# Metering the second feed-forward by credits inside the sample attention, and gating the first write-backs

### What does this kernel compute?

```python
mod = ada_mod(c, w_ada, b_ada)                        # silu(c) @ w_ada + b: 9 vectors of 1024
x = ffn_sublayer(x, mod, 0, norm_ff1, w_ff1_gu, w_ff1_down)      # SwiGLU, d_ff 2816
h = modulate(x, norm_mix, shift, scale)
dq, dk, dv, gq, gk, gv = mixer_projections(h, w_in, q_norm, k_norm)   # + rotary for the sample
o_diff = diff_attn(dq, dk, dv, lam)   # 4 heads, two softmaxes each, RMSNorm over 128
o_gqa  = gqa(gq, gk, gv)              # 8 query heads, 2 kv heads
x = x + gate * concat(o_diff, o_gqa) @ w_out
x = ffn_sublayer(x, mod, 2, norm_ff2, w_ff2_gu, w_ff2_down)
y = rmsnorm(x, final_norm)            # prompt: without cache; sample: 4096 own + 512 cached keys
```

### Which lines change?

While the sample attention runs, each group of seven or eight matmuls of the output projection and of the second feed-forward takes a credit from a pool. 60 credits are there at the outset; the score stream puts one at every fourth key tile and one at a unit's last, unless three lie unused, and 400 when it has ended. A token `FIL` lets one such group at a time ask for a bank. Extra credits are given where a closing step or the value stream would wait for a bank or a buffer that such a group holds. The streams that close a unit get priority 2 in place of 5 (the exponentials have 5). At the start, the float32 loads of blocks 2 and up of the first gate-up weight, and the write-backs of the first six, wait for the shift vector (`mod` 0); the second tile is loaded later; the squares of the first two tiles are summed by TensorE in place of VectorE; the sum for lambda comes behind `mod` 0.

```diff
+            early = kind == "gu0" and idx < NW
             def wb():
-                yield [dma("sp", s_w[kind][idx], dst, [key], [("sw", kind, idx)], nsem("wb", 4), nb // 2)]
+                if early:
+                    yield Get(ev(("mod", 0)))
+                yield [dma("sp", s_w[kind][idx], dst, [key] + ([("MOD", 0)] if early else []), [("sw", kind, idx)], nsem("wb", 4), nb // 2)]
-            gate = [("MOD", 1)] if kind == "gu0" else ...
+            gate = [("MOD", 1) if idx < 2 else ("MOD", 0)] if kind == "gu0" else ...
...
-                if (m, c) in ((1, 3), (0, 1)):
+                if (m, c) in ((1, 3), (0, 7)):
                     put("xgo")
...
+    def stats_pe(xb):
+        b = yield Get("bank")
+        for c in range(8):
+            s = yield Get("SQ")
+            yield [act(SQ[:, s, :], XB[:, xb, c, :], AF.Square, [("X", xb, c)], [("SQ", s)])]
+            yield [mm(PSB[b], ONESF[:, :], SQ[:, s, :], [("SQ", s), "ONESF"], b, start=(c == 0), stop=(c == 7), cost=0.9)]
+            put("SQ", s)
+        put(("stp", xb), b)
...
+    short = [False]
+    def spend():
+        yield Get("cr")
+        if short[0]:
+            put("cr")
...
                 for part in range(2):          # ffn, gate and up
+                    if w == 1:
+                        yield Get("FIL")
+                        yield from spend()
                     b = yield Get("bank")
                     yield [mm(...) for kc in range(8)]
+                    if w == 1:
+                        put("FIL")
...
             for i, (xb, h) in enumerate(parts):    # ffn, down
+                if w == 1:
+                    yield Get("FIL")
+                    yield from spend()
                 b = yield Get("bank")
                 for j0, j1 in ((0, 8), (8, 15), (15, NJ)):
...
+                    if w == 1 and j0:
+                        yield from spend()
                     yield [mm(...) for j in range(j0, j1)]
+                if w == 1:
+                    put("FIL")
...
+    def unblock():
+        while not S.pools["bank"] and len(S.pools["cr"]) < 2:
+            put("cr")
...
             for half in range(2):              # out_proj
+                yield Get("FIL")
+                yield from spend()
                 b = yield Get("bank")
                 yield proj(ws, half, ot, b)
+                put("FIL")
...
+    for _ in range(60):
+        put("cr")
...
+    def credit(k):
+        n = 1 if k == NKT - 1 or k % 4 == 1 else 0
+        while n and len(S.pools["cr"]) < 3:
+            n -= 1
+            put("cr")
...
                     put("Sr", sp)              # att_qk, per key tile
+                    credit(k)
                 put("qa", sl)
+        for _ in range(400):
+            put("cr")
...
         for q in range(4):                     # att_pv
+            if not S.pools["H"]:
+                short[0] = True
+                put("cr")
             ot = yield Get("H")
+            short[0] = False
...
-                S.spawn(fin_d(q, u, ot) if kind == "d" else fin_g(q, u, ot), A_PRIO)
+                S.spawn(fin_d(q, u, ot) if kind == "d" else fin_g(q, u, ot), 2)
```

More of the change, by code:

```diff
@@ L512, in build_nc @@
         put("SQ", i)
-    for nm in ("FFN", "GUL", "DNL", "INL", "NORM", "KV", "ATT", "FIN", "QT", "ACC", "TB", "PU", "PU"):
+    for nm in ("FFN", "GUL", "DNL", "INL", "NORM", "KV", "ATT", "FIN", "QT", "ACC", "TB", "PU", "PU", "FIL"):
         put(nm, 0)
@@ L534, in load_block @@
             cast_done.add((kind, idx))
+            early = kind == "gu0" and idx < NW
             def wb():
-                yield [dma("sp", s_w[kind][idx], dst, [key], [("sw", kind, idx)], nsem("wb", 4), nb // 2)]
+                if early:
+                    yield Get(ev(("mod", 0)))
+                yield [dma("sp", s_w[kind][idx], dst, [key] + ([("MOD", 0)] if early else []), [("sw", kind, idx)], nsem("wb", 4), nb // 2)]
                 setf(("wb", kind, idx))
-            gate = [("MOD", 1)] if kind == "gu0" else [("HID", 10)] if kind == "dn0" else []
+            gate = [("MOD", 1) if idx < 2 else ("MOD", 0)] if kind == "gu0" else [("HID", 10)] if kind == "dn0" else []
             return dma("pool", dst, f_w[kind][idx], gate, [key], "%s%dc" % (ring, slot), nb), wb
@@ L547, in loader @@
                 if kind == "gu0":
-                    yield Get(ev(("mod", 1)))
+                    yield Get(ev(("mod", 1 if i < 2 else 0)))
                 if kind == "dn0":
@@ L569, in setup @@
         yield [dma("sp", CB.rearrange("p g d -> p (g d)"), cvec.rearrange("a d -> (a d)").partition_broadcast(128), [], ["FIN"], "c0", 1 << 20)]
+        yield [act(CB.rearrange("p g d -> p (g d)"), CB.rearrange("p g d -> p (g d)"), AF.Silu, ["FIN"], ["FIN"], n=2048)]
+        setf("CB")
         yield [dma("sp", BADA[:, :], b_ada[:, :], [], ["BADA"], "c1", 36864)]
@@ L578, in setup @@
         yield [("dve", (lambda e: e.memset(VGS[:, :], 1.0)), [], VGK, 0.4, None)]
-        yield [act(CB.rearrange("p g d -> p (g d)"), CB.rearrange("p g d -> p (g d)"), AF.Silu, ["FIN"], ["FIN"], n=2048)]
-        setf("CB")
+        yield Get(ev(("mod", 0)))
         yield [tt(LJ[:, :, :], LPB[:, :, :].rearrange("p (a b) d -> p a b d", b=2)[:, :, 0, :],
@@ L645, in stats, with norm @@
         S.spawn(run(), prio)
-    def norm(xb, i, g, h):
-        yield Get(("st", xb))
-        yield Get("NORM")
+    def stats_pe(xb):
         b = yield Get("bank")
-        yield [mm(PSB[b], ONESF[:, :], NS[:, xb, :], [("NS", xb), "ONESF"], b, cost=0.9)]
+        for c in range(8):
[4 more added lines that the diff above has]
+        put(("stp", xb), b)
+    def norm(xb, i, g, h, pe=False):
+        if pe:
+            b = yield Get(("stp", xb))
+            yield Get("NORM")
+        else:
+            yield Get(("st", xb))
+            yield Get("NORM")
+            b = yield Get("bank")
+            yield [mm(PSB[b], ONESF[:, :], NS[:, xb, :], [("NS", xb), "ONESF"], b, cost=0.9)]
         for o in rstd_ops(b, 1.0 / D, RSTD[:, :], ["RSTD"]):
@@ L898, in tile_pair @@
             yield load_x(xb, xs[idx], None, "x%d" % xb)
-            stats(xb, None, prio)
+            S.spawn(stats_pe(xb), prio)
         q, dq = spawn_ffn_loaders(0, prio)
@@ L903, in tile_pair @@
             hs.append(h)
-            yield from norm(xb, 0, 1, h)
+            yield from norm(xb, 0, 1, h, True)
         yield Get("FFN")
@@ L963, in fin_diff @@
         yield [act(FT2[:, 0:n], OE[:, 0:n], AF.Square, ["OE"], ["FT2"], n=n)]
+        if not pu:
+            unblock()
         b = yield Get("bank")
```

### What does the profiler show before the change?

The page is one execution under the profiler, slowest core; times in us unless marked ns, Lnnn a source line. Parts: engine busy times, 40 slices in busy tenths (PEclk is TensorE's granted clock), DMA queues, the critical chain, the costliest instruction groups (busy, mean ns, idle before and its releaser), DMA issues.

```text
span 3946.2 us, 51478 instructions; the slowest of 8 cores (3928.2 to 3946.2 us)
## 1 busy us (share of the span) xinstructions
PE 3505.6 (89%) x15812; PEld 1523.4 (39%) x15812; DVE 2322.3 (59%) x3013; ACT 2048.4 (52%) x2608; POOL 99.9 (3%) x183
## 2 busy tenths in 40 slices
PE   1996899998869698998999999899989999899988
PEld 0442344443334344444334444333423433334433
DVE  5665774543554755565755676655567655655643
ACT  2213323334443434443576766677776667777631
POOL 0000000001010000000000000000000000000000
PEclk9998899999989799999999999999999999999989
DMA  8787776666536267565523423422233313332232
GB/s 215 174 208 203 210 259 186 197 210 168 166 110 187 77 179 213 176 206 198 165 88 112 136 81 115 152 92 79 90 115 133 106 63 105 133 104 86 89 124 95
DMA packets 134842, 572.79 MB, mean 145 GB/s; under 512 B 16848, under 2 KB 22480, under 8 KB 129744
## 3 DMA queue, kind: packets, MB, share of 16 engines
q1 hardware_dynamic: 118304, 491.56, 37.6%
q0 software_dynamic: 16272, 77.93, 9.2%
HBM read 540.40 MB, written 90.51 MB: 160 GB/s over the span
## 4 chain that ended last, share of the span: by engine, by line
PE 65%; ACT 15%; DVE 9%; issue 6%; DMA 4%; ACTq 0%; DVEq 0%; SPq 0%; POOL 0%; POOLq 0%
PE PSA L464 65%; ACT PT L467 10%; ACT L467 2%; DVE RG L470 1%; DVE MT L473 1%; DVE XB L473 1%; ACT HB L467 1%; DVE FIN L477 1%; DVE FIN L484 1%; DMA DR<-w_dn 1%; DVE PT L473 1%; DMA PT<-w_ada 1%; DVE NS L470 1%; ACT FIN L467 1%; DMA s_vd<-RG 1%
## 5 line engine op out<-in xcount | busy, mean ns | idle before, releaser
L464 PE MATMUL PSA<-HB,WR 128*128 128x512 bf16 x6800 | 1577.4, 388 | 143.1 <-ACT HB L467 58.4
L467 ACT ACTIVATE PT<-PSA 128x1024 bf16<-128x1024 f32 x1184 | 1151.5, 1021 | 344.3 <-PE PSA L464 324.0
L464 PEld LDWEIGHTS PSA<-HB,WR 128*128 128x128 bf16 x6800 | 669.9, 99 | 1025.9 <-issue 290.4
L464 PE MATMUL PSA<-QTS,RG 128*128 128x512 bf16 (+1 forms) x2432 | 659.4, 375 | 74.5 <-ACT PT L467 70.8
L464 PE MATMUL PSA<-PT,RG 128*128 128x512 bf16 (+1 forms) x2368 | 648.4, 381 | 28.8 <-DVE FIN L477 22.8
L464 PE MATMUL PSA<-HID,DR 128*128 128x512 bf16 x2640 | 590.8, 380 | 17.3 <-DMA DR<-w_dn 13.9
L467 ACT ACTIVATE TH<-PSA 128x512 f32<-128x512 f32 x352 | 209.6, 596 | 576.5 <-PE PSA L464 566.9
L473 DVE SCALAR_TENSOR_TENSOR TH<-TH,PSA 128x512 f32<-128x512 f32 x352 | 241.3, 686 | 343.4 <-ACT TH L467 339.6
L464 PEld LDWEIGHTS PSA<-HID,DR 128*128 128x128 bf16 x2640 | 258.0, 98 | 333.5 <-issue 26.1
L464 PEld LDWEIGHTS PSA<-QTS,RG 128*128 128x128 bf16 (+1 forms) x2432 | 195.1, 97 | 467.8 <-issue 333.6
L467 ACT ACTIVATE SQ<-XB 128x512 f32<-128x512 f32 x224 | 139.5, 627 | 431.0 <-DVE XB L473 392.6
(11 more groups left out here) (89 smaller groups left out, 1655.9 us busy)
## 6 DMA issues: line engine op xcount, KB each, us to landing
WR<-s_gu SPq DMA_DIRECT2D x308, 512.0 KB, 4.1
DR<-s_dn SPq DMA_DIRECT2D x112, 704.0 KB, 4.6
RG<-s_kt SPq DMA_DIRECT2D x64, 576.0 KB, 4.1
WR<-s_in SPq DMA_DIRECT2D x65, 512.0 KB, 5.6
RG<-s_vg SPq DMA_DIRECT2D x32, 864.0 KB, 6.4
PT<-w_ada SPq DMA_DIRECT2D x48, 512.0 KB, 8.2
RG<-s_vd SPq DMA_DIRECT2D x32, 576.0 KB, 4.8
XB<-xs SPq DMA_DIRECT2D x8, 2048.0 KB, 9.9
```

The costliest lines, as they stand in the source:

```text
L464: return ("pe", (lambda e: e.matmul(out, lhsT, rhs, start=start, stop=stop)), reads, [PK(bank)], c, None, mode)
L467: return ("act", (lambda e: e.activation(out, in_, func, **kw)), reads, writes, 0.18 + n * 0.00082, None)
```

### How long did it take before?

| what | value |
|---|---|
| median of three runs | 3947.0 us |
| the profiled execution, its time | 3947.68 us |
| its span on the slowest core | 3946.2 us |
| TensorE matmul, busy | 3505.6 us, 89% |
| VectorE busy | 2322.3 us, 59% |
| ScalarE busy | 2048.4 us, 52% |
| chain that ended last | TensorE 65%, ScalarE 15%, VectorE 9%, issue 6%, DMA 4% |
| mean granted TensorE clock of the cores | 0.959 to 0.963 |

### Did it help?

Change in run time: -1.3%.

The change made the kernel faster: the ratio of the times is 0.987, with a 95% interval of 0.983 to 0.991. Against 3947.0 us before, the runs after took 3888.95, 3891.03 and 3907.77 us. In some executions, whatever the kernel, the cores of one die or of both hold a lower granted clock and the time is longer; the ratios leave those out, and since the profiles after the change and with the credits alone were taken in such executions, they are read on cores and in stretches that kept their clock (after: the start on core 0, the attention on core 2).

A forecast was written before the change was run, and what follows sets the result against it. It took transfers to bound the start, and VectorE in differential and TensorE in grouped-query units to bound the attention. From 3947 us it took 20 for the start and 55 for the credits: 3872 us, range 3800 to 3940.

The forecast's parts named there:

- The credits: Sample attention: spreading the same feed-forward over all units saves 96 us at most over 16 pairs; 55 us counted.
- a bare stretch of 40 us is loss: Attention: stretches without feed-forward have 159 matmuls per 40 us against 187; some 180 us with TensorE below its rate.
- filler running dry: Attention, near the end of a query tile: feed-forward filler is exhausted, leaving 113 matmuls in 40 us.
- The bound per pair of units: Attention: a differential plus a grouped-query unit cost 57 + 51 = 108 us, against 114 us before the change.
- 57 us of VectorE: Differential unit: accumulations 41 us, neighbour's closing about 7 us, share of feed-forward about 9 us.
- 51 us of TensorE: Grouped-query unit: 48 us of matmuls with spread feed-forward, plus 3 us allowed for closing matmuls.
- The rate of 187 matmuls per 40 us: Attention stretches with feed-forward: TensorE's rate, used to work out 48 us of matmuls per unit.
- The start: First 110 us: holding back 7 MB of transfers takes out 25 to 29 us; 20 us counted as held transfers press later.
- The tail: Behind the attention: the last tile's 180 us stay.
- The way to the other side: Credits dropped at the cap push about 70 us behind attention, write-backs crowd loads: near 3960 us; slower by over 2%: 0.07.
- The sum: Whole kernel: 3947 less 20 for the start and 55 for the attention gives 3872 us.

### Why was the prediction right in its number and wrong in its reason?

**The main cause.** A unit's closing is the few steps that make its output from its sums. Of the 1.3% that the kernel gained (ratio 0.987), the priority of these steps gives 1.0%: with that one number changed from 5 to 2, and nothing else, the ratio to the kernel before was 0.990 [0.983, 0.996], the attention fell from 1839.5 to 1808.1 us and the tail behind it from 188.9 to 172.3 us. Before, the first square of a differential unit's closing tied in priority with the exponentials on ScalarE and lost; in one place 32 exponentials, 30.6 us, ran ahead of it without a break. That closing held the buffer token that the grouped-query closing after it needs, so the value sums were not copied out, the next unit's value matmuls stood (up to 9.4 us), and the exponentials stood for 8.7 us until these went on. It is a priority inversion: the exponentials hold back the step without which they soon can't go on. That the token is enough of a link is shown: with a second buffer for the grouped-query closings alone, old priority kept and the differential closings later still, the ratio was 0.983 [0.978, 0.987], and TensorE's waits for those copies fell from 22.8 to 0.2 us. That one buffer, without credits, priority or start, gained at least as much as the whole change.

It doesn't look like the only link. With the closings at their old priority, but the two PSUM banks that they hold given back before the square, the ratio was 0.990 [0.987, 0.992], and 17.1 us of those waits were left; but there the closings ended earlier too. When the closings had the new priority and the banks were held on until the next differential unit, the gain stayed (0.988), so holding the banks, by itself, cost nothing that was measured. What else the late closing costs is open. These waits are also fewer than the microseconds won. From the attention's first load to the end, on one core and with the same matmuls, the priority won 48.6 us, of which 22.3 are less idle time of TensorE and 26.3 a shorter busy time; the second buffer won 68.5 us, 44.6 of them idle and 23.9 busy time. Beside the waits for the copies, the feed-forward's waits for a step of VectorE fell, from 19.9 us to under 1 us with the priority and to 4.3 us with the buffer. Why the busy time fell was not separated; the granted clock in that stretch was 0.98 before and 0.99 in both. The feed-forward got on earlier as well: with the new priority alone the third own tile was stored 105 us ahead of the attention's last exponential, before 29 us behind it; but with the second buffer it was 51 us behind it, so the gain doesn't need it.

**The credits.** The prediction put the attention's gain, 55 us, down to the credits: spread feed-forward in place of dense stretches and bare ones. The trace after shows the spread (171 and 174 matmuls per 40 us in the two kinds of unit, 187 and 159 before), but it is worth nothing that can be measured. Credits and closings together gave 0.988 [0.985, 0.990], the closings alone 0.990 [0.983, 0.996]. Credits alone made the kernel slower, 1.022 [1.019, 1.025]. The step that failed is that a bare stretch of 40 us is loss. The amount of feed-forward is fixed, and what is missing in one unit is done in another: 171 and 174 are 345 matmuls in two stretches, 187 and 159 are 346. Counted by whole units (mean on one core), a differential and a grouped-query unit had 140 and 25 matmuls of output projection and feed-forward before, 80 and 88 after the change, 100 and 68 with the priority alone, 130 and 31 with the priority and the banks held on, 123 and 37 with the second buffer. The last two are nearly as uneven as before and gained as much as the even ones or more (0.988 and 0.983). The prediction also misread a row: the 40 us with 113 matmuls, taken for filler running dry, hold the wait of 9.4 us for the closing's copies.

**The bound per pair of units.** The prediction worked out 108 us for a pair, from 57 us of VectorE in the differential and 51 us of TensorE in the grouped-query unit. The attention of 1813 us after the change makes 113 us a pair, against 115 before by the same measure. The term that was too small is the grouped-query unit: it took 58 us in the mean, with VectorE busy for 20 and TensorE for 56 of them. The rate of 187 matmuls per 40 us, read from a dense stretch, was not kept there: a stretch after the change had 174. The differential unit took 54 us. With the second buffer the attention took 1757 us, or 110 a pair, but with more feed-forward left to the tail (202.5 us in place of 188.9).

**The start.** Predicted 20 us, by taking 7 MB out of the transfers ahead of the feed-forward; with the start alone the attention began 18.5 us earlier in the mean of the cores, and the ratio was 0.996 [0.993, 0.999]. The traces bear the mechanism out, with a smaller size: up to the first feed-forward matmul 16.3 MB were moved in place of 21.3, so 5.0 MB were kept out, and the DMA engines, idle before while the normalised tiles were made, now work in that time. At the prediction's 240 to 280 GB/s, 5.0 MB are 18 to 21 us. The first feed-forward matmul came 14.6 us earlier. The start has several parts (held loads and write-backs, the later second tile, the squares summed on TensorE, the order of the set-up); they were not run one by one.

**The tail.** Predicted unchanged at 180 us; it fell from 189 to 172 us, and to 172.3 us with the priority alone. Before, the last closing and the remainder of the third tile's feed-forward and final norm lay behind the attention; that is part of the closings' gain, not of the credits'.

**The way to the other side.** Dropped credits were to push about 70 us of feed-forward behind the attention. With credits and late closings that is what happened, and by more: the tail grew from 189 to 367 us, and TensorE's waits for the closings' copies from 22.8 to 71.8 us. The likely reason of the longer tail, not tried by itself, is that a late closing holds the banks while credits come and are dropped at the cap of three. The closings' priority keeps the change from it.

**The sum.** The runs give 18 us for the start and, for attention and tail together, 43 us: 3947 less both would be 3886 us; measured were 3889, 3891 and 3908. The predicted 3872 was near because the wrong term, 55 us for the credits, happened to lie close to the 43 us that the closings gave. That was luck.

The Trainium skill, in "Perfetto Trace Analysis", section "Optimization Strategy", says that a gap repeating on the engine that should be saturated can mean too little SBUF or PSUM for the next tile. The traces agree: the gap before the value matmuls came 14 times in the kernel before, though not at one length (up to 9.4 us), and 4 KB of SBUF per partition took it away. In "PSUM — Partial Sum Buffer", section "Engine vs sequencer instructions", the Trainium skill says that the queues of ScalarE and VectorE are strictly first in, first out; the trace before agrees: VectorE stood idle for 20.5 us ahead of the next unit's first cast at 2858.2 us, with the closing's next step, at 2863.7 us, behind it in the queue.

### What carries over to other kernels?

Look, in a profile with exponentials back to back, for a short step on the same engine that frees what the next unit needs; its place in the order is worth more than how the filler is spread. When a wait ends on a copy, follow it back through the tokens and buffers that the copy needed, not only through the engine named. And when several changes come together, run each alone: here one was most of the gain, and one was nothing with it and a loss without it.

### What was unexpected in the hardware?

TensorE's granted clock was 1.00 in the kernel before while it stood idle from 50 to 60 us. With the start changed, on core 3, 16 matmuls of float32 ran between 20 and 40 us, the clock then stood at 0.50, 1.2 of its 2.4 GHz, while TensorE was idle from 50 to 60 us, and it was 0.83 from 80 to 90 us, when the feed-forward ran. Before, the first 10 us of the feed-forward had 1.00 on every core, and on core 3 it was 0.66 from 100 to 110 us. The work brought forward thus begins at a lower clock; the 18 us are what is left after that.
